# Attention by residues mod 4, d=1 woven into the next stretch, and transfers of x in another order

**Trace summary.** How to read it: one execution, slowest core, us unless ns; L and a number is a source line. 1 busy time by engine, 2 the same in 40 slices (tenths; PEclk the granted TensorE clock), 3 DMA queues, 4 the chain that set the end, 5 groups by cost and what they waited for, 6 DMA issues and landing times.

```text
span 1057.5 us, 20279 instructions; the slowest of 8 cores (1044.6 to 1057.5 us)
## 1 busy us (share of the span) xinstructions
PE 895.9 (85%) x5721; PEld 483.8 (46%) x5792; DVE 594.9 (56%) x888; ACT 620.6 (59%) x992; POOL 423.2 (40%) x518
## 2 busy tenths in 40 slices
PE   0794989989899899998997887887788988789996
PEld 0342445445444454444543455554555655533442
DVE  2364455476464755646525358656657467556666
ACT  1352556456555674655744477877677877734443
POOL 5032245545246453563524554665173462600000
PEclk9997899999999999999999968978888989989999
DMA  9982423415234142241225474458465270069988
GB/s 190 160 149 94 137 64 105 111 41 156 50 105 111 36 142 60 76 137 41 70 54 143 123 180 115 126 145 185 139 153 153 78 185 22 15 245 291 298 293 302
DMA packets 126651, 139.56 MB, mean 132 GB/s; under 512 B 67152, under 2 KB 108752, under 8 KB 126032
## 3 DMA queue, kind: packets, MB, share of 16 engines
q1 hardware_dynamic: 111424, 126.33, 41.0%
q0 software_dynamic: 8448, 8.39, 5.7%
q10 hardware_dynamic: 6672, 3.54, 1.3%
HBM read 104.42 MB, written 42.21 MB: 139 GB/s over the span
## 4 chain that ended last, share of the span: by engine, by line
PE 49%; DVE 14%; DMA 12%; issue 11%; ACT 10%; SPq 2%; ACTq 1%; DVEq 1%; POOL 0%; POOLq 0%
PE pp L456 23%; PE pp L454 7%; PE pO L1315 5%; PE psc L1296 4%; DMA zt<-x 3%; ACT P L1342 3%; DVE CUM L847 3%; DVE acc L1400 2%; DMA yhl<-yh_scr 2%; DMA mnw_sb<-mnw 2%; PE pc L1522 2%; PE pc L1524 2%; ACT Pa L1342 2%; PE ptr L465 2%; DMA wso<-w_out 1%
## 5 line engine op out<-in xcount | busy, mean ns | idle before, releaser
L1342 ACT ACTIVATE P<-psc 128x1024 bf16<-128x1024 f32 (+2 forms) x128 | 115.2, 952 | 29.2 <-PE psc L1296 29.0
L1296 PE MATMUL psc<-qTb,kTb 64*128 64x128 bf16 (+1 forms) x936 | 111.5, 365 | 23.3 <-ACT P L1342 12.5
L1468 POOL TENSOR_SCALAR_AFFINE_SELECT P<-P 128x512 bf16<-128x512 bf16 x128 | 90.5, 709 | 86.8 <-ACT P L1342 86.8
L992 POOL TENSOR_TENSOR qdec<-QS,E 128x512 bf16<-128x512 f32 x32 | 47.7, 1490 | 160.4 <-ACT E L685 137.5
L1315 PE MATMUL pO<-P,V 128*128 128x128 bf16 (+1 forms) x752 | 104.1, 319 | 0.0
L1315 PEld LDWEIGHTS pO<-P,V 128*128 128x128 bf16 x752 | 83.2, 133 | 19.9 <-issue 17.2
L839 DVE CAST Vt<-pp 128x512 bf16<-128x512 f32 x32 | 22.0, 687 | 116.1 <-PE pp L454 116.1
L984 POOL TENSOR_SCALAR stB<-stS,gt 128x128 bf16<-128x128 f32 x96 | 56.3, 602 | 75.7 <-DVE stS L901 75.7
L1296 PEld LDWEIGHTS psc<-qTb,kTb 64*128 64x128 bf16 x936 | 52.7, 124 | 70.9 <-issue 58.4
L1000 POOL TENSOR_TENSOR yh<-Y,SG 128x512 bf16<-128x512 f32 x32 | 48.6, 1529 | 75.1 <-ACT SG L618 68.3
L1522 PE MATMUL pc<-WO,yT 128*128 128x512 bf16 x250 | 67.3, 390 | 11.5 <-DMA yhl<-yh_scr 11.3
(11 more groups left out here) (138 smaller groups left out, 1824.3 us busy)
## 6 DMA issues: line engine op xcount, KB each, us to landing
xt<-x SPq DMA_DIRECT2D x32, 512.0 KB, 5.3
zt<-x SPq DMA_DIRECT2D x32, 512.0 KB, 8.2
out<-zt SPq DMA_DIRECT2D x32, 512.0 KB, 5.9
V<-v_scr SPq DMA_DIRECT2D x14, 768.0 KB, 8.2
v_scr<-vst SPq DMA_DIRECT2D x32, 192.0 KB, 2.0
qk_scr<-qst SPq DMA_DIRECT2D x32, 128.0 KB, 1.9
qk_scr<-kst SPq DMA_DIRECT2D x32, 128.0 KB, 1.9
yh_scr<-yh SPq DMA_DIRECT2D x32, 128.0 KB, 2.5
```

Of the source, the lines that this page charges most:

```text
L1296: ins = e.matmul(out=t[:, hh, col:col + w], lhsT=kTb[s % 2][hp, ks], rhs=qTb[s % 2][hp, qs], start=True, stop=True)
L1342: e.activation(out=cols_of(prob(g)[:], g), in_=cols_of(psc[ring_of_unit[g] % 2][:], g), func=AF.Exp, scale=0.125).then_inc(s_exp, 1)
L1468: ins = e.affine_select(out=same, in_=same, pattern=[[0, 2], [0, 2], [1, 128]], compare_op=ALU.is_ge, fill=0.0, base=0, channel_multiplier=-1)
```

**Old kernel.**

| | us |
|---|---|
| time, median of 3 runs (1058.49 to 1063.93) | 1061.46 |
| the profiled execution's own time | 1059.08 |
| its span, slowest of 8 cores (1044.6 to 1057.5) | 1057.5 |
| PE / DVE / ACT / POOL busy | 895.9 / 594.9 / 620.6 / 423.2 |
| stage A, about | 0 to 608 |
| stage B, about | 608 to 921 |
| stage C, about | 921 to 1057 |

**Computes.**

```python
DILATED_PATTERNS = ((128, 1), (512, 4), (2048, 16))

def _longnet_mixture(q, k, v):
    outs = [_dilated_window_attn(q, k, v, w, d) for (w, d) in DILATED_PATTERNS]
    m_all = jnp.stack([o[1] for o in outs], axis=0)
    m_top = jnp.max(m_all, axis=0)
    wts = jnp.exp(m_all - m_top)
    num = sum(wts[i][..., None] * outs[i][0] for i in range(len(outs)))
    den = sum(wts[i] * outs[i][2] for i in range(len(outs)))
    return num / den[..., None]

# in the layer
hn = _rmsnorm(x, mix_norm_w[layer])
proj = hn @ w_in[layer]
...
attn = _longnet_mixture(bhse(aq), bhse(ak), bhse(av))
rec = _hgrn2_chunked(hh(hquery), hh(hkey), hh(hi), hh(jnp.log(f)))
y_attn = _head_rmsnorm(attn, ...) * jax.nn.silu(ag)
y_hgrn = _head_rmsnorm(rec, ...) * jax.nn.silu(hg)
x = x + concatenate([y_attn, y_hgrn]) @ w_out[layer]
return _rmsnorm(x, final_norm_w)
```

**Modification.** The attention units are put in another order. A stretch now goes by the residue r of the query mod 4: the four residues mod 16 that belong to r (d=16), then r itself (d=4), are summed in one PSUM group of 512 queries and copied out with a step of 4 floats into one of two `acc`. d=4 is now multiplied with values 256 queries at a time where it can be. d=1 closes each 512 queries; its last two groups of a stretch lie between the residues of the next stretch (the list has a ninth round, for the last). VectorE does an eviction before a mask, and scaling and gating are moved to steps with an eviction of their own ahead of them; `accF` has 4 buffers. V16 and V4 are loaded by residue as their last use passes, V1 by halves. The output weights are asked for one at a time. In stage C the first yh blocks and 3 tiles of x are asked for within the last stretch, the next 3 after its last residue group. In stage A the weight loads wait for the first tiles of x, and x of tile 1 is loaded when W_ak has landed, ahead of the query stores instead of behind them. The score blocks and the rings of P buffers follow the new order (not shown).

```diff
-        V16 = sb("V16", [128, 16, 2, 192], BF16)
+
+
+        keys_queries(0)
+        V16 = sb("V16", [128, 4, 4, 2, 192], BF16)
+        V4 = sb("V4", [128, 4, 5, 192], BF16)
+        V1 = [sb(f"V1_{i}", [128, 9, 192], BF16) for i in range(2)]
         AM = sb("AM", [128, 256], F32)
         mska = [sb(f"mska{b}", [128, 2, 4, 128], BF16) for b in range(2)]
         scx = sb("scx", [128, 2], F32)
-        Pa = [sb(f"Pa{i}", [128, 2, 512], BF16) for i in range(5)]
-        Pp4 = sb("Pp4", [128, 2, 512], BF16)
+        Pc = [sb(f"Pc{i}", [128, 2, 512], BF16) for i in range(7)]
+        P1 = [sb(f"P1_{i}", [128, 2, 512], BF16) for i in range(6)]
         Pp1 = sb("Pp1", [128, 2, 128], BF16)
-        P4 = [sb(f"P4_{i}", [128, 2, 512], BF16) for i in range(6)]
-        P1 = [sb(f"P1_{i}", [128, 2, 512], BF16) for i in range(6)]
-        accF = [sb(f"accF{i}", [128, 2, 512], F32) for i in range(2)]
-        acc = sb("acc16", [128, 2, S // 2], F32)
-        stretch_tiles(1)
+        acc = [sb(f"acc{i}", [128, 2, S // 2], F32) for i in range(2)]
+        accF = [sb(f"accF{i}", [128, 2, 512], F32) for i in range(4)]
+        keys_queries(1)
...
 
+            e.wait_ge(s_W["ak"], 32)
+            for j in H4:
+                e.wait_ge(s_hn, j + 1)
+                e.dma_start(out=xt[j][:], in_=x_v[1][:, j, :]).then_inc(s_xt[j], 16)
             for st in range(NST):
                 tsl = slice(st * 512, (st + 1) * 512)
                 if st:
@@ -383,10 +385,6 @@
                 for c in H4:
                     e.wait_ge(s_qst, 4 * st + c + 1)
                     e.dma_start(out=qk_d[c][:, tsl], in_=qst[c % 2][:]).then_inc(s_qo[c % 2], 16)
-                if st == 0:
-                    for j in H4:
-                        e.wait_ge(s_hn, j + 1)
-                        e.dma_start(out=xt[j][:], in_=x_v[1][:, j, :]).then_inc(s_xt[j], 16)
                 for c in H4:
...
-            for k in KINDS:
+
+            for n, k in enumerate(KINDS):
                 for m in range(2):
+                    if (n, m) == (0, 1):
+                        e.wait_ge(s_xt[1], 16)
+                    if n == 1 and m == 0:
+                        e.wait_ge(s_xt[3], 16)
                     e.dma_start(out=W[k][:, 4 * m:4 * m + 4, :], in_=win_v[:, 4 * m:4 * m + 4, WCOL[k]:WCOL[k] + 512]).then_inc(s_W[k], 16)
             for n, (t, val) in enumerate(((stC, 0.0), (attm[0], 0.0), (attm[1], 0.0), (vst[0], 1.0), (vst[1], 1.0))):
...
         units = []
-        for s in range(8):
-            b, c = divmod(s, 4)
-            for n in range(4 if b == 0 else 8):
-                units.append((s, "a", n, 0))
-            if b:
-                units.append((s, "p4", 4, 0))
-                units.append((s, "p1", 4, 0))
-            for st in range(4 * b, 4 * b + 4):
-                for kind in ("d4", "d1"):
-                    for k in range(2):
-                        units.append((s, kind, st, k))
+        last_of = {}
+        for s in range(9):
+            for r in H4:
+                if s < 8:
+                    if s < 4:
+                        units += [(s, "a", r, 0), (s, "d4", r, 0), (s, "d4", r, 1)]
+                    else:
+                        units += [(s, "a", r, 0), (s, "d4", r, 0), (s, "a", r, 1), (s, "d4", r, 1)]
+                    last_of[s, "C", r] = len(units) - 1
+                if s and r < 2:
+                    units += [(s - 1, "d1", 2 + r, 0), (s - 1, "d1", 2 + r, 1)]
+                    last_of[s - 1, "D", 2 + r] = len(units) - 1
+            if s < 8:
+                if s >= 4:
+                    units.append((s, "p1", 0, 0))
+                for st in range(2):
+                    units += [(s, "d1", st, 0), (s, "d1", st, 1)]
...
             res = []
             if kind == "a" and b == 0:
                 for i in H4:
-                    res.append((g, i * 128, 128, slice(i * 128, (i + 1) * 128), 16, (4 * n + i, 0)))
+                    res.append((g, i * 128, 128, slice(i, 512, 4), V16[:, n, i, 0]))
             elif kind == "a":
                 for i in range(2):
-                    o = (n % 2) * 256 + i * 128
                     for kb in range(2):
-                        res.append((g, (2 * i + kb) * 128, 128, slice(o, o + 128), 16, (2 * n + i, kb)))
+                        res.append((g, (2 * i + kb) * 128, 128, slice(2 * k + i, 512, 4), V16[:, n, 2 * k + i, kb]))
+            elif kind == "d4" and b == 0:
+                for j in (2 * k, 2 * k + 1):
+                    w = 256 if j < 3 else 128
+                    res.append((g, (j % 2) * 256, w, slice(j * 128, j * 128 + w), V4[:, n, j]))
+            elif kind == "d4" and k == 0:
+                res.append((g, 0, 256, slice(0, 256), V4[:, n, 1]))
+                res.append((g, 256, 128, slice(384, 512), V4[:, n, 4]))
+                res.append((g, 384, 128, slice(0, 128), V4[:, n, 0]))
             elif kind == "d4":
-                for i in range(2):
-                    r = 2 * k + i
-                    o = slice(r, 512, 4)
-                    if n % 4:
-                        res.append((at[s, "d4", n - 1, k], i * 256 + 128, 128, o, 4, (r, n - 1 - 3 * b)))
-                    elif b:
-                        res.append((at[s, "p4", 4, 0], r * 128, 128, o, 4, (r, 0)))
-                    res.append((g, i * 256, 128, o, 4, (r, n - 3 * b)))
+                for j in range(2):
+                    res.append((g, j * 256, 256, slice(j * 256 + 128 * (1 - j), j * 256 + 128 * (1 - j) + 256), V4[:, n, 2 + j]))
             elif kind == "d1":
-                j = 4 * n + 2 * k - 15 * b
-                if k == 0 and n % 4:
-                    res.append((at[s, "d1", n - 1, 1], 384, 128, slice(0, 128), 1, (j - 1,)))
+                def block(j):
+                    return v1_block(b, n // 2, j)
+
+                j = 4 * n + 2 * k
+                if k == 0 and n:
+                    res.append((at[s, "d1", n - 1, 1], 384, 128, slice(0, 128), block(j - 1)))
                 elif k == 0 and b:
-                    res.append((at[s, "p1", 4, 0], 0, 128, slice(0, 128), 1, (0,)))
-                res.append((g, 0, 256, slice(k * 256, k * 256 + 256), 1, (j,)))
+                    res.append((at[s, "p1", 0, 0], 0, 128, slice(0, 128), block(-1)))
+                res.append((g, 0, 256, slice(k * 256, k * 256 + 256), block(j)))
                 if k == 0:
-                    res.append((g, 256, 256, slice(128, 384), 1, (j + 1,)))
+                    res.append((g, 256, 256, slice(128, 384), block(j + 1)))
                 else:
-                    res.append((g, 256, 128, slice(384, 512), 1, (j + 1,)))
+                    res.append((g, 256, 128, slice(384, 512), block(j + 1)))
             return res
 
 
-        def group_of(g):
+        def v1_block(b, half, j):
+            return V1[half][:, j + b if half == 0 else j - 7, :]
+
+
+        def queries_of(g):
             s, kind, n, k = units[g]
-            if kind == "a":
-                return s * 8 + (n if s < 4 else n // 2)
-            return s * 8 + 4 + n % 4
+            return (s, "D" if kind == "d1" else "C", n)
...
 
             def evict(g):
                 s, kind, n, k = units[g]
-                G = group_of(g)
+                G = group[queries_of(g)]
                 e.wait_ge(s_pv, pv_after[g])
-                if kind == "a":
-                    if s:
-                        e.wait_ge(s_ev, s * 8)
-                    r0 = 4 * (G % 8)
-                    dst = acc[:].rearrange("p h (i r) -> p h r i", r=16)[:, :, r0:r0 + 4, :]
-                    e.tensor_copy(out=dst, in_=pO[G % 2][:].rearrange("p h (r i) -> p h r i", r=4)).then_inc(s_ev, 1)
+                if kind == "d4":
+                    if s >= 2:
+                        e.wait_ge(s_ev, group[s - 2, "D", 3] + 1)
+                    e.tensor_copy(out=acc[s % 2][:, :, n::4], in_=pO[G % 2][:]).then_inc(s_ev, 1)
                 else:
-                    m = s * 4 + n % 4
-                    e.wait_ge(s_ev, s * 8 + 4)
-                    if m >= 2:
-                        e.wait_ge(s_Y1b, 2 * m - 2)
-                    e.tensor_tensor(out=accF[m % 2][:], in0=pO[G % 2][:], in1=acc[:, :, (n % 4) * 512:(n % 4) * 512 + 512], op=ALU.add).then_inc(s_ev, 1)
+                    m = s * 4 + n
+                    e.wait_ge(s_ev, group[s, "C", 3] + 1)
+                    if m >= 4:
+                        e.wait_ge(s_Y1b, 2 * m - 6)
+                    e.tensor_tensor(out=accF[m % 4][:], in0=pO[G % 2][:], in1=acc[s % 2][:, :, n * 512:(n + 1) * 512], op=ALU.add).then_inc(s_ev, 1)
...
+            scaled_at, free = {}, 0
             for step in range(NSTEP):
-                if step < NU and units[step][1] == "a":
-                    mask(step)
+                for n in sums_at(step, Y_LAG):
+                    at_ = max(step, free)
+                    while at_ < step + 4 and at_ - ADD_LAG not in closes:
+                        at_ += 1
+                    scaled_at[at_] = [n]
```

(148 more changed lines are left out.)

56 lines of the change are left out of this document (16 added, 40 removed).

**Outcome.** Slower: a run takes 0.6% more time than it did.

| | before | after |
|---|---|---|
| time, us, median of 11 runs each | 1058.32 | 1066.64 |
| ratio to before, 95% interval | | 1.006, 1.0034 to 1.0086 |
| PE / DVE / ACT busy of the profiled core, us | 895.9 / 594.9 / 620.6 | 891.9 / 618.5 / 618.1 |

The account below looks back on a forecast made before the run. No engine was full in stage B; ACT with its hand-overs would become the limit. Savings of 26 us there, 7 us from the key store and 8 us for yh gave 1020 us; 4 us given back made 1024 us, range 1004 to 1046.

Parts of the forecast that it names:

- The attention's new order: Stage B: 16 us of TensorE's waits for copies and 10 us of value matmul work go, 26 us off.
- The copy: VectorE in stage B: a copy with a step of 4 takes near 1.2 us, the direct wait nearly gone.
- The value matmuls: Stage B: one of 256 columns replaces two of 128, some 190 times; 10 of up to 32 us taken.
- Stage A: Before the attention: the key store of 12.7 us leaves the chain, later weights take back part; 7 us off.
- Stage C: At its start: the 7.4 us wait for yh falls away, loaded in the last stretch with six x tiles; 8 us.
- The rival that was named: Stage B: single-buffered V4, V16 and SyncE waits hold PE 6 us or more per stretch; 1070 us; chance of slower 0.06.

**Why the prediction was wrong.**

**The main cause.** The change was forecast to take 37 us off and the kernel became 0.6% slower, because it also puts VectorE's scaling of each finished norm off until a step with an eviction ahead of it, while the reciprocal root that the scaling reads has one buffer. ScalarE, which makes all exponentials, then waits for VectorE: 32.7 us in 13 places, none before. The prediction gave this deferral, which stands in the diff, no term: that is the step that failed, and it turned a gain into a loss. With scaling alone put back at once the kernel ran at 0.985 of the time of before (0.977 to 0.994), and with scaling still deferred but two buffers for the root at 0.984 (0.977 to 0.991), against 1.006 (1.003 to 1.009) as changed. Both edits leave the new order of units alone, and each brings the time some 2% down, so the cause is shown; without it the change is a gain of 1.5%. Between first and last scores, in means over the 8 cores, in us (waits are idle gaps of more than 0.15 us; the norm's chain is squares, logarithm and root):

| | first to last scores | ScalarE's waits | of them in the norm's chain | TensorE's waits | granted clock |
|---|---|---|---|---|---|
| before | 305.3 | 65.4 | 32.6 | 55.0 | 0.86 |
| changed | 301.0 | 69.1 | 36.3 | 57.4 | 0.86 |
| changed, scaling at once | 282.1 | 50.0 | 17.7 | 45.2 | 0.91 |
| changed, two buffers for the root | 283.6 | 49.6 | 11.1 | 45.6 | 0.90 |

The two edits treat the wait for scaling differently (33.7 to 16.0 us on one core with the first, to nothing with the second) but take the same 19 us off ScalarE's waits as a whole, and the time follows the whole. About 12 us of the gain is idle time of TensorE; the other 6 to 7 us are the same matmuls done in less time, at a granted clock of 0.91 and 0.90 instead of 0.86.

**The attention's new order: right in direction, and hidden.** The prediction expected TensorE's waits for four copies in a row to go, and 26 us off the attention: 16 from these waits and 10 from fewer value matmuls. The waits of the value matmuls for copies did go (17.6 us before, none after), and with scaling at once the time from first to last scores fell from 305.3 to 282.1 us, 23.2 us. As changed it fell by 4.3 us. That 23.2 is near 26 is in part luck: TensorE's waits fell by 10 us instead of 16, the copies cost more than forecast, and the clock, for which the forecast had no term, was granted at 0.91 instead of 0.86.

**The copy: wrong.** The prediction put it at 1.2 us with a step of 4 floats and named no row for that; 1220 ns is what the addition of the same size takes, which writes without a step. The copy took 2015 ns, more than the 1893 ns with a step of 16. Written without a step, which puts the sums in the wrong places, it took 1222 ns, and the changed kernel then took 0.996 of before (0.991 to 1.001) instead of 1.006. The step costs here whether it is 4 or 16. The Trainium skill ("SBUF — State Buffer", in a note of the section "Door 1: The DMA port swizzle") gives 4 fp32 as how far one can stride for free, and also says that each access that crosses to a new line of 16 bytes pays, as each write with a step of 4 floats does. 2015 ns against 1222 ns differ from the first statement and agree with the second.

**The value matmuls: wrong.** The prediction took 10 of a possible 32 us from 256 columns instead of twice 128. All value matmuls together were busy 139.3 us before and 138.3 us after (means over the 8 cores). There are fewer, but the step in PSUM moved: before, d=16 wrote neighbouring columns and d=4 every fourth; now d=16 writes every fourth and d=4 neighbouring ones. At full granted clock, over all 8 cores, a d=16 matmul of 128 columns started at the median 56 ns after the one before it in the kernel before and 109 ns in the kernel after; d=4 had 109 ns for 128 columns before and has 109 ns for 256 now. By these spacings, as an estimate, 384 matmuls of d=16 lose 20 us, and d=4 (480 matmuls of 128 columns before, 192 of 256 and 96 of 128 now) gains 26 us. So the prediction priced the 128 columns from rows in which the step was hidden, and missed that d=16 would take it over. The shape, the operands and the clock are the same and only the written columns differ, but no run changes the step alone. The Trainium skill says in the same note of "SBUF — State Buffer" that accesses to PSUM that aren't contiguous slow matmuls down; the two traces agree, with 56 and 109 ns.

**The tail: no term for it.** Between the last scores and the first output matmul the kernel spent 13.8 us before and 23.2 us after. Before, d=4 units lay between the d=1 groups that close each norm. Now the last four groups of d=1 follow each other two units apart, and each needs squares, sum, logarithm, root, scaling and gate through single buffers. With scaling at once the tail is still 21.1 us, and with masks, evictions, squares and sums served in the old order too it is 18.0 us. The 4.2 us that remain to 13.8 us belong to the new order of units or to another thing that the change did: it sums each norm 8 units behind its last one instead of 7 and scales it 10 behind instead of 9. The two were not tried apart.

**Stage A: 7 us forecast, none came.** The prediction took the store of the keys, 12.7 us in the chain of waits behind loads of x, out of the path. A store of the queries took its place with 15.4 us, since it now stands behind the same 2 MB of x. The first projection matmuls start 4 us earlier (33.1 instead of 37.0 us), and by those of the attention's values both kernels are even (90.4 and 89.9 us).

**Stage C: 8 us forecast, none came.** The chain named a wait of 7.4 us for yh, the recurrence's part of the output matmul's input. But the last norm ended at 927.3 us and yh landed at 927.96: a parallel path 0.7 us shorter, and on five of the eight cores of the same execution the norm was the later one. With yh asked for some 40 us earlier and the attention as before, the tail was 13.8 us again, and the two outer parts together gave a ratio of 0.9995 (0.9968 to 1.0022). Six tiles of x in advance didn't shorten stage C either (127.9 and 127.3 us).

**The rival that was named** was the queue on SyncE with its single V4 and V16 buffers, at 6 us or more in each stretch and 1070 us in all. The measured 1066.6 us are near that by chance. The queue showed in places, PE waiting 8.8 us in all for queries that were asked for behind gates, and VectorE 7.8 us for a gate, on one core (1.7 us for queries on another). It was not the cause: both edits that gave 2% left that queue as it is.

**What to carry to other kernels.**

When work is put off on an engine that has time to spare, list who waits for its result and how many buffers lie between: a single buffer hands the delay to the engine that isn't idle. A chain of waits names the release that came last, not what its removal is worth: look for when the second-last one came, and whether the other cores name the same one. And don't price a strided write from an unstrided one of the same size, nor take a price from a row that mixes both.

**What the runs showed of the hardware that was not expected.**

- A VectorE copy of 128x1024 fp32 from PSUM took 1222 ns to neighbouring floats, 2015 ns to every fourth and 1893 ns to every sixteenth (in groups of four residues).
- A matmul of 128 columns that wrote every fourth fp32 column of PSUM took the time of one of 256 neighbouring columns: at full granted clock 109 ns from start to start, against 56 ns for 128 neighbouring columns; at half the clock 213 against 107 ns (medians, all cores of both kernels).
- VectorE's mask of d=16 took 690 ns at the median and at most 695 ns before on the profiled core, when GpSimd's masks lay in other parts of the stretch; with the two interleaved it took up to 1122 ns, 818 ns in the mean, and the scaling 864 instead of 775 ns. Of the 384 masks of all 8 cores after, the 185 with no GpSimd mask beside them took 704 ns at most, and the 199 with one took 1030 ns at the median; of the 21 of 384 that had one beside them before, none took over 701 ns. The Trainium skill ("SBUF — State Buffer", section "Who interferes with whom") says that a VectorE instruction with two SBUF inputs contends with a GpSimd instruction that reads SBUF; mask and scaling both have two such inputs, and the times after agree with it. No run separates it.
